# A decoder trunk in Bass: the rows are transposed before the norm's g and b, which are folded into the column factors

### Which function is being tuned?

```python
def layer_norm(x, g, b):
    mu = jnp.mean(x, axis=-1, keepdims=True)
    var = jnp.mean(jnp.square(x - mu), axis=-1, keepdims=True)
    return (x - mu) * lax.rsqrt(var + LN_EPS) * g + b

cs = silu(c)
for l in range(2):
    sh1, sc1, g1, sh2, sc2, g2 = split(cs @ w_ada[l] + b_ada[l], 6)
    u = x * (1 + sc1) + sh1
    # one input projection; forgetting attention and dilated attention of 8 heads each,
    # each branch to 1024 columns, merged by sigmoid gates, then @ w_o
    y = token_mixer(u, ...)
    x = layer_norm(ALPHA * x + (1 + g1) * y, ln_g[l, 0], ln_b[l, 0])
    u = x * (1 + sc2) + sh2
    # sigmoid router, top 8 of 64 SwiGLU experts (width 256), limited to 4 of 8 groups, and one shared expert
    y = moe(u, ...)
    x = layer_norm(ALPHA * x + (1 + g2) * y, ln_g[l, 1], ln_b[l, 1])
```

### Which lines change?

ScalarE now writes (z - mean) * rstd of a tile, without g and b, into `parts[tt]`; TensorE transposes that. g and b come in as columns too (`lnc`, two more loads per layer), and VectorE folds them with scale and shift into `modf`, which the modulation of `uT` uses. VectorE still makes x with g and b in `xs`, now behind ScalarE's pass. In the first norm of a layer, tile 0's eight transposes stand in the middle of the last block of the wo matmuls. The modulation for the next layer moves from the head of the layer loop to the end of its body. The splits of x go from GpSimd to VectorE, tile by tile. The first gather of a layer writes four PSUM banks in place of two used twice.

```diff
-        z = wide[:, 0:2 * D].rearrange("p (t n) -> p t n", t=TT)
+        zs = [wide[:, a * D:(a + 2) * D].rearrange("p (t n) -> p t n", t=TT) for a in (4, 0)]
...
-        xrest = wide[:, 3 * D:5 * D].rearrange("p (t n) -> p t n", t=TT)
...
+        first_banks = ((HB, GB), YB)
...
+                for i, w in enumerate((ln_g, ln_b)):
+                    pool.dma_start(lnc[:, :, i, :], w.rearrange("l w (p t) -> l p w t", t=KT)[l], allow_slow_non_contiguous=True)\
+                        .then_inc(lnc_in, 16)
...
+                pool.wait_ge(xt_ready, l * 8 + 4)
...
-                pool.wait_ge(xp0_ready, l + 1)
-                pool.tensor_tensor(xrest, xs[:, :, :], xp[:, 0, :, :], ALU.subtract).then_inc(xr_ready, 1)
-                pool.wait_ge(xp1_ready, l + 1)
-                pool.tensor_tensor(xp[:, 2, :, :], xrest, xp[:, 1, :, :], ALU.subtract).then_inc(xp2_ready, 1)
-                pool.wait_ge(xp2_ready, l + 1)
...
+            def transpose_x(which, tt, src):
+
                 for t in range(KT):
-                    m = nc.tensor.transpose(ps[x_bank(which, tt) + t // 4][:, t % 4 * P:t % 4 * P + P], xs[:, tt, t:D:KT], ident)
+                    m = nc.tensor.transpose(ps[x_bank(which, tt) + t // 4][:, t % 4 * P:t % 4 * P + P], src[:, t:D:KT], ident)
...
                         for t in range(KT):
+                            if tt and half and t == KT // 2:
+                                pe.wait_ge(n_ready, l * 4 + 1)
+                                transpose_x(1, 0, parts[0])
                             m = mm(ps[4 + 2 * tt + half][:, :], mergedT[:, t, tt * P:tt * P + P], w[:, t, :], t == 0, t == KT - 1)
                             if freed and t < KT - 1:
                                 free(m)
                     m.then_inc(wo_ready, 1)
                 freed += [slot_of(WO_AT) + i for i in range(2)] + [slot_of(WO_AT + 1) + i for i in range(2)]
 
-                transpose_x(1, 0, l * 4 + 3)
-
                 n = SHARED_AT
                 for tt in range(TT):
                     if tt:
-                        transpose_x(1, 1, l * 4 + 4)
+                        pe.wait_ge(n_ready, l * 4 + 2)
+                        transpose_x(1, 1, parts[1])
...
                 for quarter in range(4):
-                    if quarter == 2:
-                        pe.wait_ge(xg_act, fills + 1)
-                    gather((base * ROUNDS + l) * 2, fills + quarter // 2, 0, quarter, (GB, HB))
-                pe.wait_ge(xg_dve, fills + 2)
-                apart(pe)
+                    gather((base * ROUNDS + l) * 2, fills + quarter // 2, 0, quarter, first_banks[quarter // 2])
...
                         for t in range(KT):
+                            if t == 2 and q == 0:
+                                pe.wait_ge(xg_dve, n + 2 * l + 1)
                             if t == 6 and q % 2 == 0:
...
-                    transpose_x(0, tt, l * 4 + 5 + tt)
+                    pe.wait_ge(n_ready, l * 4 + 3 + tt)
+                    transpose_x(0, tt, parts[tt])
...
+            def modulate(which, tt, sets, banks_ready):
+
+                act.wait_ge(modf_ready, sets)
+                for b in range(tt, 2):
+                    act.wait_ge(xt_ready, banks_ready + 2 * tt + b + 1)
+                    for t in range(4 * b, 4 * b + 4):
+                        m = apply(uT[:, t, tt * P:tt * P + P], ps[x_bank(which, tt) + b][:, t % 4 * P:t % 4 * P + P], ACT.Identity,
+                                  scale=modf[:, which, 0, t:t + 1], bias=modf[:, which, 1, t:t + 1])
+                    m.then_inc(u_act, 1)
+
+            for tt in range(TT):
+                modulate(0, tt, 1, 0)
...
-                def norm_sqrt(which, tt):
+                def scaled(which, tt):
+
                     act.wait_ge(ve_ready, l * 4 + 2 * which + tt + 1)
                     apply(sd[:, tt:tt + 1], ve[:, tt:tt + 1], ACT.Sqrt).then_inc(sd_ready, 1)
-
-                norm_sqrt(0, 0)
-                modulate(1, 0)
-                norm_sqrt(0, 1)
-                modulate(1, 1)
-                act.wait_ge(x_ready, l * 4 + 4)
-                apply(xp[:, 0, :, :], xs[:, :, :]).then_inc(xp0_ready, 1)
+                    act.wait_ge(nmr_ready, l * 4 + 2 * which + tt + 1)
+                    apply(parts[tt][:, :], zs[which][:, tt, :], ACT.Identity, scale=rstd[:, tt:tt + 1], bias=nmr[:, tt:tt + 1]).then_inc(n_ready, 1)
+
+                def x_part(tt):
+
+                    act.wait_ge(x_ready, l * 4 + 3 + tt)
+                    apply(xp[:, 0, tt, :], xs[:, tt, :]).then_inc(xp0_ready, 1)
+
+                scaled(0, 0)
+                modulate(1, 0, l * 2 + 2, l * 8 + 4)
+                x_part(0)
+                scaled(0, 1)
+                modulate(1, 1, l * 2 + 2, l * 8 + 4)
+                x_part(1)
                 act.wait_ge(logits_ready, l * 2 + 2)
                 apply(score[:, :, :], ps[4][:, 0:2 * NE].rearrange("p (t n) -> p t n", t=TT), ACT.Sigmoid)\
                     .then_inc(score_ready, 1)
+                for tt in range(TT):
+                    act.wait_ge(xr_ready, l * 2 + tt + 1)
+                    apply(xp[:, 1, tt, :], parts[tt][:, :]).then_inc(xp1_ready, 1)
                 act.wait_ge(shgu_ready, l + 1)
                 apply(shs, ps[5][:, :], ACT.Silu).then_inc(shs_ready, 1)
-                act.wait_ge(xr_ready, l + 1)
-                apply(xp[:, 1, :, :], xrest).then_inc(xp1_ready, 1)
...
-                norm_sqrt(1, 0)
-                norm_sqrt(1, 1)
+                for tt in range(TT):
+                    scaled(1, tt)
+                    modulate(0, tt, l * 2 + 3, l * 8 + 8)
...
-                first_used(v, v, 1, 0)
+                first_used(v, modf[:, 0, 1 - v, :], v, 1, 0)
+            dve.wait_ge(red_used, 2)
+            dve.sem_inc(modf_ready, 1)
+            modulate(0, 0)
...
+                def folded(which, vectors_used, after):
+
+
+                    dve.wait_ge(lnc_in, l * 32 + 32)
+                    dve.wait_ge(red_used, vectors_used)
+                    V.tensor_tensor(modf[:, which, 0, :], lnc[:, after, 0, :], modc[:, 2 + which, :], ALU.mult)
+                    step(V.tensor_tensor(modf[:, which, 1, :], lnc[:, after, 1, :], modc[:, 2 + which, :], ALU.mult))
+                    V.tensor_tensor(modf[:, which, 1, :], modf[:, which, 1, :], modc[:, which, :], ALU.add).then_inc(modf_ready, 1)
+                    dve.wait_ge(modf_ready, l * 2 + 2 + (which == 0))
...
+                folded(1, reductions(l, 3), 0)
...
+                        folded(0, reductions(l, 6), 1)
...
-                    else:
-                        statistics(1)
-                        normalised(0)
-                    normalised(1)
-
-                norm(0, lambda tt, half: ps[4 + 2 * tt + half], lambda tt, half: dve.wait_ge(wo_ready, l * 2 + 1 + tt))
-                modulate(1)
-
...
+                    step(m)
+
+                def statistics(which, tt):
...
+                def scaled(which, tt):
+
+                    dve.wait_ge(sd_ready, l * 4 + 2 * which + tt + 1)
+                    step(V.reciprocal(rstd[:, tt:tt + 1], sd[:, tt:tt + 1]))
+                    V.scalar_tensor_tensor(nmr[:, tt:tt + 1], mv[:, tt, 0:1], -1.0, rstd[:, tt:tt + 1], ALU.mult, ALU.mult).then_inc(nmr_ready, 1)
+
+                def normalised(which, tt):
+
+                    z = zs[which]
+                    dve.wait_ge(n_ready, l * 4 + 2 * which + tt + 1)
+                    dve.wait_ge(ln_in, l * 64 + 32 * (which + 1))
+                    step(V.scalar_tensor_tensor(z[:, tt, :], z[:, tt, :], mv[:, tt, 0:1], lnp[:, 0, :], ALU.subtract, ALU.mult))
+                    V.scalar_tensor_tensor(xs[:, tt, :], z[:, tt, :], rstd[:, tt:tt + 1], lnp[:, 1, :], ALU.mult, ALU.add)\
+                        .then_inc(x_ready, 1)
+
+                def x_rest(tt):
+
+                    dve.wait_ge(xp0_ready, l * 2 + tt + 1)
+                    V.tensor_tensor(parts[tt][:, :], xs[:, tt, :], xp[:, 0, tt, :], ALU.subtract).then_inc(xr_ready, 1)
+
+                for tt in range(TT):
+                    gated(0, tt, lambda tt, half: ps[4 + 2 * tt + half], lambda tt, half: dve.wait_ge(wo_ready, l * 2 + 1 + tt))
+                    statistics(0, tt)
+                    scaled(0, tt)
+                    normalised(0, tt)
+                modulate(1, l * 8 + 4)
+                for tt in range(TT):
+                    x_rest(tt)
...
+                for tt in range(TT):
+                    dve.wait_ge(xp1_ready, l * 2 + tt + 1)
+                    V.tensor_tensor(xp[:, 2, tt, :], parts[tt][:, :], xp[:, 1, tt, :], ALU.subtract).then_inc(xp2_ready, 1)
...
-                norm(1, lambda tt, half: ACC[tt * 2 + half], lambda tt, half: dve.wait_ge(acc_ready, l * 4 + 2 * tt + half + 1))
+                acc, acc_there = lambda tt, half: ACC[tt * 2 + half], lambda tt, half: dve.wait_ge(acc_ready, l * 4 + 2 * tt + half + 1)
+                gated(1, 0, acc, acc_there)
+                statistics(1, 0)
```

(72 more changed lines are left out.)

### What does the profiler show before the change?

How to read it: one execution, slowest core, us unless ns; L and a number is a source line. 1 busy time by engine, 2 the same in 40 slices (tenths; PEclk the granted TensorE clock), 3 DMA queues, 4 the chain that set the end, 5 groups by cost and what they waited for, 6 DMA issues and landing times.

```text
span 1758.6 us, 24710 instructions
## 1 busy us (share of the span) xinstructions
PE 1666.1 (95%) x8918; PEld 924.4 (53%) x8984; DVE 650.9 (37%) x1210; ACT 431.0 (25%) x907; POOL 45.2 (3%) x49
## 2 busy tenths in 40 slices
PE   4999999899999999999969999998999999999996
PEld 3467775744444444444424877664444444444443
DVE  0764333522323223223268533244323223223225
ACT  1102330223222222222220123122222222222222
POOL 1100000200000000000010000011000000000000
PEclk9999999899999999999979989999999999999998
DMA  9997213479999999999759942235999999999980
GB/s 355 388 389 287 96 72 123 189 286 384 381 383 386 382 377 391 379 378 387 291 210 373 361 175 96 90 150 193 377 387 382 386 377 386 381 382 392 383 365 24
DMA packets 101767, 535.18 MB, mean 304 GB/s; under 512 B 8928, under 2 KB 8976, under 8 KB 51792
## 3 DMA queue, kind: packets, MB, share of 16 engines
q1 hardware_dynamic: 99760, 529.54, 76.0%
q0 software_dynamic: 1952, 4.93, 0.8%
HBM read 533.39 MB, written 1.05 MB: 304 GB/s over the span
## 4 chain that ended last, share of the span: by engine, by line
PE 90%; DVE 4%; DMA 2%; issue 2%; ACT 2%; SPq 1%; POOL 0%; DVEq 0%; POOLq 0%; PEldq 0%; ACTq 0%
PE ps L477 88%; DMA ring<-in_w_ada 1%; PE ps L858 1%; ACT wide L908 1%; ACT uT L908 1%; DVE parts L1061 1%; SPq L368 1%; PE ps L686 0%; PE ps L860 0%; DVE wide L1233 0%; DVE wide L1221 0%; PE ps L536 0%; DVE mid L1300 0%; DVE mid L1309 0%; PE ps L885 0%
## 5 line engine op out<-in xcount | busy, mean ns | idle before, releaser
L477 PE MATMUL ps<-ring,mid 128*64 128x512 f32 (+1 forms) x2208 | 524.1, 596 | 7.1 <-DVE mid L1211 3.0
L477 PEld LDWEIGHTS ps<-ring,mid 128*64 128x64 f32 (+1 forms) x2208 | 176.8, 141 | 331.9 <-issue 330.2
L477 PE MATMUL ps<-ring,small 128*64 128x512 f32 (+1 forms) x1280 | 250.2, 561 | 9.6 <-DMA ring<-in_w_ada 9.6
L477 PE MATMUL ps<-uT,ring 128*128 128x256 f32 (+1 forms) x1024 | 224.5, 381 | 3.8 <-ACT wide L908 3.8
L477 PEld LDWEIGHTS ps<-mid,wide 128*128 128x128 bf16 x1632 | 182.7, 145 | 73.3 <-issue 54.9
L477 PE MATMUL ps<-mid,wide 128*128 128x256 bf16 x1632 | 205.2, 276 | 6.3 <-DVE mid L1326 4.0
L477 PEld LDWEIGHTS ps<-uT,ring 128*128 128x128 f32 x1024 | 188.2, 208 | 35.4 <-ACT wide L908 7.2
L477 PE MATMUL ps<-wide,small 128*128 128x512 bf16 x726 | 178.4, 378 | 6.9 <-ACT wide L908 3.1
L908 ACT ACTIVATE small<-ps 128x256 f32<-128x256 f32 (+2 forms) x170 | 68.6, 404 | 378.0 <-PE ps L477 364.4
L1363 DVE SCALAR_TENSOR_TENSOR wide<-ps,wslot,wide 128x512 f32<-128x512 f32 x128 | 96.1, 751 | 165.9 <-ACT wide L908 165.9
L908 ACT ACTIVATE wide<-ps,wslot 128x512 bf16<-128x512 f32 x128 | 87.9, 687 | 279.4 <-PE ps L477 279.4
(11 more groups left out here) (142 smaller groups left out, 879.1 us busy)
## 6 DMA issues: line engine op xcount, KB each, us to landing
ring<-in_w_exp_gate SPq DMA_DIRECT2D x128, 1024.0 KB, 8.1
ring<-in_w_exp_up SPq DMA_DIRECT2D x128, 1024.0 KB, 10.5
ring<-in_w_exp_down SPq DMA_DIRECT2D x128, 1024.0 KB, 8.0
ring<-in_w_ada SPq DMA_DIRECT2D x56, 1024.0 KB, 14.4
ring<-in_w_in SPq DMA_DIRECT2D x40, 1024.0 KB, 8.7
ring<-in_w_o SPq DMA_DIRECT2D x8, 1024.0 KB, 7.3
ring<-in_w_br_fox SPq DMA_DIRECT2D x4, 1024.0 KB, 8.3
ring<-in_w_br_dil SPq DMA_DIRECT2D x4, 1024.0 KB, 12.2
```

Source lines behind the costliest of these rows:

```text
L477: return nc.tensor.matmul(dst, lhsT, rhs, start=start, stop=stop, **kw)
```

### What were the times without the change?

| | |
|---|---|
| time, median of 3 runs | 1754.65 us (1751.56 to 1757.75) |
| profiled execution, its own time | 1760.29 us |
| its span | 1758.6 us, granted clock 0.972 |
| TensorE matmul busy | 1666.1 us, 95% |
| VectorE busy | 650.9 us, 37% |
| ScalarE busy | 431.0 us, 25% |
| GpSimd busy | 45.2 us, 3% |
| DMA | 535.18 MB, mean 304 GB/s |
| chain that ended last | TensorE 90%, VectorE 4%, DMA 2%, ScalarE 2%, issue 2% |
| TensorE transposes waited for VectorE's x | 23.5 us in 4 waits, longest 11.0 |

### What happened to the run time?

The edit saved 1.2% of the run time.

The changed kernel takes 1734.55 us (median of 6 runs, 1730.43 to 1738.3) beside 1754.54 us (1751.56 to 1757.98) for the kernel before: ratio 0.9878, 95% interval 0.9857 to 0.9899, 20.0 us less. I had predicted 1746.5 us with a range from 1737 to 1757: the direction was right, and the gain came out more than twice as large.

A forecast was written before the change was run, and what follows sets the result against it. TensorE was taken to bound the kernel almost everywhere, 1666.1 us busy of a span of 1758.6. The terms summed as -19 + 5.5 + 4 + 1 = -8.5, giving about 1746.5 us, range 1737 to 1757.

The forecast's parts named there:

- a gain of 19 us in the middle of the two layers: Layer middles: 2.5 + 7.4 - 2.5 + 2.2 = about 9.5 us saved per layer, 19 for two layers.
- a better clock could add a little: Remark beside the 19 us gain of the middles; no size given and no term in the sum.
- The transposes inside wo: Middle of a layer: tile 0's transposes run during wo's last matmuls, so 2.55 us idle ahead of the router matmuls goes.
- Splits off GpSimd: Routing: VectorE's slowed operations save 2.4 + 3.8 and about 1.2 us; its last split costs 2 x 1.23, per layer.
- the rival I had named: Routing's end: set by the shared expert's matmuls, not VectorE; each middle gives only 4 us, 1760 us; slower got 0.13.
- Four PSUM banks for the first gather: First gather: the 1.18 us stop ahead of its second half goes, and about 1 at the loop's entry; 2.2 per layer.
- Layers' ends: Layer ends: second x 4 us later, so the next layer's bias comes 5.5 us later and the output 4.
- the case against me: Strongest way to the other side: middles give only 4 us each, layer ends cost 12, 1760 us; slower got 0.13.
- Folded factors: The two attentions: folding the factors costs about 1 us in all.

### Why the gain was larger than predicted

The forecast was 1746.5 us, with a range from 1737 to 1757, from a gain of 19 us in the middle of the two layers and losses of 5.5 + 4 us at their ends and 1 us in the attention. (1754.65 less these 8.5 us is 1746.2; the 0.3 is a slip of mine.) The kernel took 1734.55 us for 1754.54. The gain in the middles and the loss at the ends came where they were forecast. The step that failed is the clock of TensorE: "a better clock could add a little" stood beside the forecast, and the sum gave it nothing.

The main cause of the measured 20 us is that in each layer the stretch from the first wo matmul to the first expert matmul shrank, 77.7 to 65.6 us and 76.7 to 65.6, together 23.2 us. Of this 17.3 us is TensorE's idle time (10.4 + 11.1 to 2.1 + 2.1), a little less than the forecast 19, and 5.9 us is its busy time (67.3 + 65.6 to 63.5 + 63.5), the same matmuls at a better clock. With the splits on GpSimd, the first tile's transposes behind wo and the two banks all put back, these stretches took 77.2 and 78.8 us and the kernel 1761.95 us beside 1758.36, slower than the kernel before.

What each part gives in such a stretch, from the profiled execution of the changed kernel with that part put back (us, layer 0 and layer 1):

| put back | forecast per layer | the stretch grew | by TensorE's idle time | by its busy time |
|---|---|---|---|---|
| splits on GpSimd | 4.9 | 3.9, 3.9 | 2.4, 2.6 | 1.5, 1.4 |
| transposes behind wo | 2.5 | 5.7, 4.4 | 2.6, 2.6 | 3.1, 1.8 |
| two banks | 2.2 | 1.9, 3.6 | 3.1, 3.3 | -1.2, 0.3 |
| all three | about 9.5 | 11.6, 13.2 | 7.9, 7.9 | 3.7, 5.3 |

The idle times add up, 8.1 and 8.4 us singly for 7.9 together, and stay 1.6 below the forecast. The busy times are the clock; singly they give 3.4 and 3.5 us, together 3.7 and 5.3, and they are the term that the forecast left at nothing.

Step by step:

- **The transposes inside wo, forecast to save 2.5 us of waiting per layer: the wait was right, its price was not.** The wait was 2.55 us. What I hadn't priced is the clock behind it. With the transposes alone put back the stretches grew by 5.7 and 4.4 us, and the kernel took 1750.32 us. The router's and the shared expert's matmuls of both tiles took 22.3 to 23.8 us in each of the six profiled layers that have this wait (the kernel before, the transposes put back, all three put back), and 19.1 to 20.7 in the eight without it (the changed kernel and the three variants that keep the transposes inside wo). With the wait filled by matmuls whose result nobody reads they took 19.1 in both layers, at a granted clock of 1.00 in the stretch for 0.93 and 0.95, which shows the clock apart from the wait. Where the slow matmuls lie differs: in layer 0 of the kernel before, the granted clock was 1.00 in the wo matmuls and still in the 15 us with the wait of 2.55, and 0.77 in the 15 us from 318, behind it and a second wait of 1.59. The Trainium skill, "TensorE: Matmul & The Clock Gate", section "What's actually happening", says that the clock follows how busy the engine has recently been; the trace agrees, with 1.00 in the busy wo matmuls and 0.77 behind two waits.
- **Splits off GpSimd, forecast 7.4 us of VectorE's time saved less 2.5 of new work, 4.9 us per layer: too much.** With the splits alone put back each stretch grew by 3.9 us, 2.4 to 2.6 of it idle time, and the kernel took 1740.53 us. Part of VectorE's savings was hidden, because TensorE's own work ends just as late: in the changed kernel the shared expert's last matmuls end at 325.25 and the gather starts at 325.34. This was the rival I had named, that the shared expert's matmuls set the end, and it holds for about half of the term. The mechanism is seen in that run, where two products of VectorE took 4.04 us for 0.42 while GpSimd worked 4.21. The Trainium skill, "SBUF — State Buffer", section "SBUF: two separate sides", says that GpSimd and VectorE (in a two-port mode, or with two inputs in SBUF) share a pair of ports, which one holds for a whole instruction while the other is blocked. The trace agrees: VectorE's pair ended at 325.81, GpSimd's at 325.76.
- **Four PSUM banks for the first gather, forecast 2.2 us per layer: undersized.** With two banks put back the stops were 1.18 us in the middle of the gather and 1.95 and 2.11 at the entry of the expert loop, which I had put at about 1. The stretches grew by 1.9 and 3.6 us and the kernel took 1744.46 us.
- **Layers' ends, forecast 5.5 + 4 us of loss: right in cause, small by 2.6.** Measured in the stages 7.2 + 4.9, which is the 12 us that I had named only for the case against me. ScalarE's second square root stood behind a modulation, so VectorE waited 2.49 us for it and then modulated too before it finished the second x, 4.0 us later than before; the next layer's bias and the output came late, and TensorE waited 6.59 us for its first adaLN sum where it had waited 0.23. That sum started 4.5 us later, less than the 5.5 forecast, and from there to the attention the matmuls took 85.5 us for 82.7, at a granted clock of 0.95 for 0.98. These 2.8 us I hadn't counted. With the second norm put ahead of the modulation on both engines the loss went, 11.2 of 12.1 us, and the kernel took 1723.7 us.
- **Folded factors, forecast 1 us of loss: nothing.** The attention took 99.9 us before and 94.8 after, and the 5.1 us between are three blocks of matmuls at a lower clock, 5.41 us each for 3.72; without them both are 94.8. VectorE's three operations of 0.17 us lie in its idle time.
- **Not forecast:** the first round of the experts, 1.7 us per layer, again clock (518.8 us for 520.5; the first 32 instructions took 7.09 us for 8.78). It came back only with all three parts put back, and then in one of the two layers.

In sum the stages outside attention and branches give 18.1 us: 23.2 in the middles, 3.4 in the experts and 3.6 at the start, less 12.1. Of the 3.6 at the start most is chance, since variants with the same program up to there needed 142.8 to 144.1 us for the changed kernel's 140.8. The middles alone, 23.2 for the forecast 19, would not have left my range; the clock outside them did.

Left open: how much of the median gain is the clock in the attention, which differs between executions of one program, and whether a wait in the middle makes that more frequent. The kernel with the transposes put back behind wo lost 15.8 us by its median but 10.1 in its stretches; no run told these apart.

### What carries over to other kernels?

Price a wait of TensorE at its length plus the matmuls behind it at the lower clock: here 2.55 us of waiting cost 4.4 to 5.7. The slow matmuls can come later than the ones right behind the wait, so compare the busy time of the whole stretch. Where two engines share the end of a stage, put the operation that others wait for (here the second norm) ahead of the one that is needed later, and look for what a rotated loop makes late. Before a gain is read off two profiled executions, compare a stage that the change doesn't touch.

### What was not expected of the hardware?

- The attention of one layer took 94.8 to 95.0 us at a granted clock of 1.00, or 99.9 to 100.0 at 0.95, with nothing between, in programs that are the same up to that point (layer 0 of the changed kernel and of the variant with transposes behind wo). Where it was 0.95, blocks of 16 matmul instructions of the gate projection took 5.41 us for 3.72, in three of the sixteen heads. So 10 of the 29.9 us between the two profiled executions say nothing about the change. One such block in the kernel before:

```profile
162.47 5.41 PE L477 MATMUL ps<-uT,ring 128*128 128x256 f32 x16
```

- The same two waits (2.55 and 1.59 us) left their slow matmuls in different places in the two layers of one execution: with the transposes behind wo the first tile's took 12.5 us and the second's 11.1 in layer 0, and 9.6 and 12.7 in layer 1.
- A filling of six float32 matmuls of 128x512 took 5.32 us, more than the 2.55 us to be filled, and the stretch still became shorter than with the wait left empty.
